# A two-network kernel: the last halves of each feed-forward in another order, its last two downs by token half, and the last norm's scale row made in another step

## The chip, the cores and the metric

The kernel runs on one core of one Trainium2 chip, as one launch. The metric is the device time of the launch in microseconds (us); less is better. Several runs were timed and their median is the figure.

## What is computed

The reference takes 256 tokens of width 1024 in f32 and sends them through two networks, one behind the other. What matters here is the feed-forward, which comes eight times, four times in each network:

```python
def swiglu_ffn(h, w_in, w_out):
    g, u = jnp.split(h @ w_in, 2, axis=-1)
    return (jax.nn.silu(g) * u) @ w_out          # 1024 -> 2816 -> 1024

def gated_post_add(x, y, g_post, gate, weight):  # first network
    return x + weight * gate[:, None, :] * rms_norm(y, g_post)

h = h + HALF * _swiglu(_rmsnorm(h, ffn1_norm[l]), ffn1_w_in[l], ffn1_w_out[l])   # second network
```

In the first network each of two layers is feed-forward, mixer (a short convolution, then attention), feed-forward; each part has a norm with shift and scale before it and the gated add behind it. The gates, shifts and scales are columns of `silu(c) @ ada_w`. In the second network each of two layers is feed-forward, mixer, feed-forward with plain norms and half adds, and the output is a last norm.

## The kernel before

**Tiles and stages.** `make_plan` (line 132) lists the stages in order: norm, ffn, post, norm, conv, ... Every weight is stored in tiles of 128 x 2048 f32 (1 MB) in the order of use. SyncE (from line 528) streams them, half a tile (512 KB) at a time, into a ring of three tiles; the load of a half waits until the half three tiles before it is done with. All of the schedule is written out by hand in five instruction streams that meet at counting semaphores.

**Halves.** f32 products are made from three matmuls of rounded values (`mm3`). For that each half tile in the ring is split: ScalarE copies it to `w_hi` with rounding (`hi`, line 1337) and VectorE subtracts that from the original into `w_lo` (`lo`, line 1908). There are three slots for split halves. So `hi` of half q waits for `half_used`, until half q-3 has been used by TensorE; `lo` of q waits for `hi` of q; TensorE waits for `lo` of q (`half_wait`), counted in `halves_left`. `advance(to)` splits, in order, what has not been split yet up to half `to`. A stage's halves are counted from `st.half`, here q.

**A feed-forward** has 66 halves. The hidden width of 2816 is 22 hidden tiles of 128. `gate_up` (line 622) of hidden tile hh uses two halves, gate and up, 24 matmuls of 256 tokens each, into one of two front banks. ScalarE applies silu to the gate (`gate`, in its `ffn`, line 1473), VectorE multiplies by the up part, casts the product to `act_hi` and subtracts to get `act_lo` (`gated`, line 2092; line 2096 is the product, 2101 the cast, 2103 the low part); `act_hi` and `act_lo` have one place for even and one for odd hidden tiles, so the cast waits until the down of hh-2 is done (`slot_free`). `down` (line 638) of hh uses one half, 12 matmuls of 512 columns (`spread`, line 601): four banks, bank b holding token half b//2 and columns half b%2, with three matmuls each. The banks 0 to 3 collect over all 22 downs; `y_sums` tells of banks 0 to 2 as each is complete and the last `half_used` tells of bank 3. In a step s of the 11 steps the order on TensorE is gate_up 2s+1, gate_up 2s+2, down 2s, down 2s+1 (`pattern`), and behind ten such steps (line 654):

```python
gate_up(st, q + 6 * FFN_STEPS - 4, HALVES - 1)     # halves 62, 63: hidden tile 21
down(st, q + 6 * FFN_STEPS - 2, HALVES - 2)        # half 64: hidden tile 20
down(st, q + 6 * FFN_STEPS - 1, HALVES - 1)        # half 65: hidden tile 21
```

In the second network's four feed-forwards the steps are turns of a hardware loop; in the first network's they are written out, since riders and rows come between. ScalarE's stream at the end is: silu of tile 21, `root_table` (line 1362, a one-element Sqrt that makes the table of Sqrt be loaded), `advance(q + 66)`. Halves 66 and 67 are the first two of the next stage.

**What follows a feed-forward.** `post` (lines 1449 and 2052): ScalarE first calls `advance(st.half + 1)`, so splits up to half 67, and then squares the four banks with their sums; VectorE multiplies bank by bank with the row of scales (line 2056), makes the inverse of the first token half's mean square (`inverse`, line 1987: lines 1990 and 1993) before bank 3's product, and adds to x. `half_add` (line 2135) on VectorE adds half of each bank to x (line 2139). Then `norm` (lines 1384 and 2001): ScalarE again `advance(st.half + 1)`, four squares of x, two roots, scaled copies; TensorE, which has been given filler matmuls (`keep_clock`, 18 behind a post and 10 behind a half add), transposes (line 596); then come the parts of h and the next stage's matmuls.

**Riders and rows.** Tiles of `ada_w` ride in the stream between those of the first network (`FFN_RIDERS`, `spaced`); VectorE reduces each at once in two passes (`modulate`, line 1937, recorded at 1946). When the scale columns of a post are complete, TensorE turns them into a row after step `ROW_STEP` of a feed-forward (`row_turn`), ScalarE copies it (`row_copy`), and GpSimd's queue writes it to memory and broadcasts it back over the partitions into `sq` (`post_row`, line 1859: DMAs at lines 1864 and 1868). There are six such rows; the sixth belongs to the post of feed-forward (1, 2), the fourth and last of the first network. Line 565 is every matmul's, line 1333 every ScalarE instruction's.

Of the kernel before, what the change touches and what calls it, by code (L numbers as in the profile page):

```python
# [14 lines left out]
P = 128  # L15
TOK = 256
# [92 lines left out]
        return self.made - 1  # L109


ROW_STEP = {0: 6, 2: 6, 3: 2, 5: FFN_STEPS - 2}


class Engines:
# [4 lines left out]


FFN_RIDERS = {(0, 0): 16, (0, 2): 16, (1, 0): 20, (1, 2): 4}
RIDER_AT = []
FILL_KS = (range(0, 3), range(3, 6), range(6, 8))

# [6 lines left out]
def make_plan():  # L132

    at = dict(tile=0, half=0, turn=0, sums=0, front=0, norm=0, pre=0, post=0, update=0, ffn=0, branch=0, scaled=0)
    plan = []

    def add(kind, **kw):
        plan.append(Stage(kind, at, **kw))

        plan[-1].after = plan[-2].kind if len(plan) > 1 else None  # L140
        writers = [st.kind for st in plan[:-1] if st.kind in ("post", "half", "resid")]
        plan[-1].x_from = writers[-1] if writers else None
        st, weights = plan[-1], USES[kind].get("tile", 0)
        st.tiles, n = [], at["tile"]
        for i in range(-1, weights):
            if i >= 0:
                st.tiles.append(n)
                n += 1
            for _ in range(st.riders.count(i)):
                RIDER_AT.append(n)  # L150
                n += 1
        for k, m in USES[kind].items():
            at[k] += m
        at["tile"] = n
        st.ada = len(RIDER_AT)

    add("ada", riders=[-1] * 6)
    for layer in range(2):
        if layer == 1:
            add("norm", mod="kv")  # L160
            add("kv", riders=spaced(8, 9))
        for i in range(3):
            add("again" if (layer, i) == (1, 0) else "norm", mod=(layer, i))
            if i != 1:
                add("ffn", riders=[0] * 2 * (layer == i == 0) + spaced(FFN_RIDERS[layer, i], FFN_TILES))
                add("post", mod=(layer, i), source="ffn")
            else:
                if layer:
                    add("nsa")
                else:  # L170
                    add("conv", riders=spaced(8, 12))
                    add("lin4", rhs="conv_y")
                add("post", mod=(layer, i), source="lin4")
    for layer in range(2):
        add("norm", mod=None, gain=f"ffn1{layer}")
        add("ffn")
        add("half")
        add("norm", mod=None, gain=f"mix{layer}")
        add("mix", layer=layer)
        add("gates", layer=layer)  # L180
        add("branch", layer=layer)
        add("lin4", rhs="u")
        add("resid")
        add("norm", mod=None, gain=f"ffn2{layer}")
        add("ffn")
        add("half")
    add("final", mod=None, gain="final")
    return plan, at
# [134 lines left out]
def build(nc, consts_d, vecs_d, c_d, x_d, last_d, cmp_d, lora_d, weights_d, row_d, out_d):  # L323
    with ExitStack() as ctx:
# [233 lines left out]
        def _(pe):  # L558
# [79 lines left out]
            def down(st, q, hh, turn=0):  # L638
# [3 lines left out]
                a = slice(hh % 2 * TOK, (hh % 2 + 1) * TOK)  # L642
                spread(q % SLOTS, act_hi[:, a], act_lo[:, a], hh == 0, hh == HALVES - 1).then_inc(half_used, 1)

            rows_made = Counter()

            def row_turn():
# [6 lines left out]
            def ffn(st):  # L654
                q = st.half
                gate_up(st, q, 0, first=True)

                def pattern(s, turn=0):
                    gate_up(st, q + 6 * s + 2, 2 * s + 1, turn)
                    gate_up(st, q + 6 * s + 4, 2 * s + 2, turn)  # L660
                    down(st, q + 6 * s + 6, 2 * s, turn)
                    down(st, q + 6 * s + 7, 2 * s + 1, turn)

                if st.riders:
                    for s in range(FFN_STEPS - 1):
                        pattern(s)
                        if ROW_STEP.get(rows_made.made) == s:
                            row_turn()
                else:
                    pattern(0)  # L670
                    with pe.Fori(0, FFN_STEPS - 2) as turn:
                        pattern(1, turn)
                gate_up(st, q + 6 * FFN_STEPS - 4, HALVES - 1)
                down(st, q + 6 * FFN_STEPS - 2, HALVES - 2)
                down(st, q + 6 * FFN_STEPS - 1, HALVES - 1)

            def linear(st, n_tiles, wait=None, first=0):

# [652 lines left out]
        def _(act):  # L1331
# [141 lines left out]
            def ffn(st):  # L1473
# [13 lines left out]
                if st.riders:  # L1487
                    for s in range(FFN_STEPS - 1):
                        gate(2 * s + 1, 6 * s + 3)
                        advance(q + 6 * s + 7)  # L1490
                        gate(2 * s + 2, 6 * s + 5)
                        advance(q + 6 * s + 11)
                        if ROW_STEP.get(rows_made.made) == s:
                            row_copy()
                else:
                    with act.Fori(0, FFN_STEPS - 1) as turn:
                        gate(1, 3, turn)
                        hi(q + 6, turn)
                        hi(q + 7, turn)
                        gate(2, 5, turn)  # L1500
                        for i in range(8, 12):
                            hi(q + i, turn)
                    at_half[0] = q + 6 * FFN_STEPS
                gate(HALVES - 1, 6 * FFN_STEPS - 3)
                root_table()
                advance(q + 6 * FFN_STEPS + 0)

# [393 lines left out]
        def _(dve):  # L1901
# [187 lines left out]
            def ffn(st):  # L2089
                q = st.half  # L2090

                def gated(hh, turn=0, slot_free=None):
                    f, h = st.front + hh, HALVES * st.ffn + hh
                    a = slice(hh % 2 * TOK, (hh % 2 + 1) * TOK)
                    dve.wait_ge(silu_ready, turn * 2 + (h + 1))
                    tt(act_t[:, a], silu_t[:, (f % 2) * TOK:(f % 2 + 1) * TOK], half(FRONT[f % 2], 1), ALU.mult  # L2096
                       ).then_inc(front_taken, 1)
                    if slot_free is not None:
                        dve.wait_ge(half_used, turn * 6 + slot_free)
                    dve.wait_ge(front_taken, turn * 2 + (f + 1))  # L2100
# [7 lines left out]
                if st.riders:  # L2108
                    for s in range(FFN_STEPS - 1):
                        gated(2 * s + 1, 0, q + 6 * s + 2)  # L2110
                        advance(q + 6 * s + 8)
                        gated(2 * s + 2, 0, q + 6 * s + 7)
                        advance(q + 6 * s + 11)
                else:
                    with dve.Fori(0, FFN_STEPS - 1) as turn:
                        gated(1, turn, q + 2)
                        lo(q + 6, turn)
                        lo(q + 7, turn)
# [2 lines left out]
                        lo(q + 9, turn)  # L2121
                        lo(q + 10, turn)
                        lo(q + 11, turn)
                    at_half[0] = q + 6 * FFN_STEPS
                gated(HALVES - 1, 0, q + 6 * FFN_STEPS - 4)
                advance(q + 6 * FFN_STEPS + 0)

            def bank_wait(st, p):
# [705 lines left out]
def weight_tiles(a):  # L2834
# [19 lines left out]
    def put_ffn(w_in, w_out):  # L2854
        for hh in range(HALVES):
            c = slice(hh * P, (hh + 1) * P)
            put(np.concatenate([w_in[:, c], w_in[:, D_FF:][:, c]], axis=1))
            if hh and (hh % 2 == 0 or hh == HALVES - 1):
                s = (hh - 1) // 2
                if hh == HALVES - 1:  # L2860
                    s = FFN_STEPS - 1
                put_flat(w_out[s * TILE_COLS:(s + 1) * TILE_COLS].reshape(2, P, D).transpose(1, 0, 2).reshape(P, 2 * D))

    def put_rows(w):
        for i in range(4):
# [87 lines left out]
```

## Time and profile before

| | us |
|---|---|
| median of 3 runs | 2502.56 |
| lowest, highest | 2501.92, 2503.19 |
| span of the profiled execution, first to last instruction | 2502.1 |
| TensorE matmuls busy | 2374.3 (95%) |
| VectorE busy | 1670.2 (67%) |
| ScalarE busy | 1186.4 (47%) |
| DMA, mean over the span | 192 GB/s |

The profile page gives no time of its own execution beside the span. Busy times are sums over the whole span, which has stages with different limits; they say which engine is loaded, not what a stage waits for. Matmuls are pipelined: a row's duration is longer than the distance to the next one's start, and the distance is what a matmul costs.

### The profile page before, as it was taken

What the parts mean: (1) busy time and instruction counts of PE and PEld (TensorE: products, weight loads), DVE (VectorE), ACT (ScalarE), POOL (GpSimd) and SP (SyncE); (2) the same over time, 40 slices, a digit from 0 to 9 for tenths busy, and PEclk for the clock granted to TensorE, in tenths of its full rate; (3) what the DMA queues carried; (4) which work ended last, traced back from release to release, by engine and by line L of the source; (5) the groups of instructions that cost most, each with busy time, mean ns of one, the idle gap of its engine ahead of it and who ended that gap; (6) DMA issues with size and microseconds to landing.
All of it is one profiled execution on the core that took longest, in us unless ns stands there. A gap on an engine that the chain in (4) does not pass through costs nothing.

```text
span 2502.1 us, 50249 instructions
## 1 busy us (share of the span) xinstructions
PE 2374.3 (95%) x19576; PEld 2222.4 (89%) x19576; DVE 1670.2 (67%) x2657; ACT 1186.4 (47%) x1779; POOL 12.2 (0%) x28
## 2 busy tenths in 40 slices
PE   4999999999999889999999998999999999999998
PEld 4998989989999768998999998899999999888998
DVE  6777977777788766666556575665565575856555
ACT  4445354453444565445446563554454465636443
POOL 0000000000000000000000000000000000000000
PEclk9999999999999999999999999999999999999999
DMA  8886868867788314664555342455555553404553
GB/s 327 285 282 218 288 250 284 282 214 280 262 311 307 113 52 153 205 220 156 187 183 180 122 130 68 137 173 185 185 169 185 184 169 110 151 30 160 193 186 123
DMA packets 130450, 481.63 MB, mean 192 GB/s; under 512 B 14608, under 2 KB 14656, under 8 KB 129776
## 3 DMA queue, kind: packets, MB, share of 16 engines
q1 hardware_dynamic: 128448, 468.36, 55.4%
q0 software_dynamic: 1840, 10.93, 1.2%
q8 instruction: 124, 2.03, 0.3%
q14 instruction: 38, 0.31, 0.0%
HBM read 478.15 MB, written 1.07 MB: 192 GB/s over the span
## 4 chain that ended last, share of the span: by engine, by line
PE 52%; issue 35%; DVE 5%; ACT 5%; DMA 2%; POOL 0%; DVEq 0%; SPq 0%; ACTq 0%; POOLq 0%
PE bank L565 51%; ACT w_hi L1333 2%; DMA ring<-weights 1%; DVE w_lo L1912 1%; ACT work L1333 1%; ACT sq L1333 1%; PE bank L596 1%; DVE y L1946 1%; ACT L1333 1%; DMA rows<-row 0%; PE bank L1149 0%; DVE work L2372 0%; DVE sq L2721 0%; DVE work L2719 0%; DVE work L2161 0%
## 5 line engine op out<-in xcount | busy, mean ns | idle before, releaser
L1912 DVE TENSOR_TENSOR w_lo<-ring,w_hi 128x1024 fp32r<-128x1024 f32 x715 | 870.7, 1223 | 586.8 <-ACT w_hi L1333 580.9
L565 PE MATMUL bank<-h_hi,w_hi 128*128 128x256 f32 x3896 | 1117.3, 287 | 32.2 <-DVE w_lo L1912 16.5
L1333 ACT ACTIVATE w_hi<-ring 128x1024 fp32r<-128x1024 f32 x726 | 764.8, 1057 | 789.5 <-PE bank L565 712.2
L565 PE MATMUL bank<-h_lo,w_hi 128*128 128x256 f32 x3896 | 1106.8, 284 | 0.0
L565 PE MATMUL bank<-h_hi,w_lo 128*128 128x256 f32 x3896 | 1106.5, 284 | 0.0
L565 PEld LDWEIGHTS bank<-h_hi,w_hi 128*128 128x128 f32 x3896 | 751.1, 193 | 46.4 <-issue 26.4
L565 PEld LDWEIGHTS bank<-h_lo,w_hi 128*128 128x128 f32 x3896 | 751.3, 193 | 3.5
L565 PEld LDWEIGHTS bank<-h_hi,w_lo 128*128 128x128 f32 x3896 | 750.8, 193 | 0.1
L565 PE MATMUL bank<-w_hi,act_hi 128*128 128x512 f32 x704 | 275.0, 391 | 0.0
L565 PE MATMUL bank<-w_lo,act_hi 128*128 128x512 f32 x704 | 274.9, 391 | 0.0
L565 PE MATMUL bank<-w_hi,act_lo 128*128 128x512 f32 x704 | 273.9, 389 | 0.0
L1333 ACT ACTIVATE silu_t<-bank 128x256 f32<-128x256 f32 x176 | 67.6, 384 | 299.8 <-PE bank L565 299.7
L1946 DVE CUSTOM_DVE_ANT_0 y<-ring,v_first 128x1024 f32<-128x1024 f32 x160 | 189.3, 1220 | 14.3 <-DMA ring<-weights 14.0
L565 PEld LDWEIGHTS bank<-w_hi,act_lo 128*128 128x128 f32 x704 | 132.2, 188 | 28.1
L565 PEld LDWEIGHTS bank<-w_hi,act_hi 128*128 128x128 f32 x704 | 132.5, 188 | 25.2
L565 PEld LDWEIGHTS bank<-w_lo,act_hi 128*128 128x128 f32 x704 | 132.5, 188 | 24.1
L2096 DVE TENSOR_TENSOR act_t<-silu_t,bank 128x256 f32<-128x256 f32 x176 | 73.4, 417 | 64.8 <-ACT silu_t L1333 64.7
L565 PE MATMUL bank<-w_hi,h_hi 128*128 128x128 f32 (+1 forms) x320 | 105.4, 329 | 11.6 <-DVE w_lo L1912 7.7
L565 PE MATMUL bank<-work 64*64 64x64 f32 (+9 forms) x2452 | 108.5, 250 | 7.7 <-issue 2.0
L565 PEld LDWEIGHTS bank<-work 64*64 64x64 f32 (+6 forms) x2452 | 85.6, 140 | 28.5 <-issue 15.9
L565 PE MATMUL bank<-w_hi,h_lo 128*128 128x128 f32 (+1 forms) x320 | 103.2, 323 | 0.0
L565 PE MATMUL bank<-w_lo,h_hi 128*128 128x128 f32 (+1 forms) x320 | 103.2, 323 | 0.0
(216 smaller groups left out, 1746.5 us busy)
## 6 DMA issues: line engine op xcount, KB each, us to landing
ring<-weights SPq DMA_DIRECT2D x886, 512.0 KB, 4.8
work<-cmp POOLq DMA_DIRECT2D x1, 4096.0 KB, 14.2
sq<-rows POOLq DMA_DIRECT2D x6, 512.0 KB, 6.4
work<-lora POOLq DMA_DIRECT2D x2, 1024.0 KB, 5.0
x<-x_in SPq DMA_DIRECT2D x1, 1024.0 KB, 11.4
out<-y SPq DMA_DIRECT2D x2, 512.0 KB, 2.6
const_sb<-consts SPq DMA_DIRECT2D x1, 854.0 KB, 13.0
const_sb<-consts POOLq DMA_DIRECT2D x1, 726.0 KB, 7.2
```

The costliest lines, as they stand in the source:

```text
L565: return nc.tensor.matmul(out, lhsT, rhs, start=start, stop=stop, skip_group_check=skip)
L596: ins = nc.tensor.transpose(chunk(st, j)[:, t * P:(t + 1) * P], xs[:, 2 * t + o, j % 4 * P:(j % 4 + 1) * P], K("ident"))
L1333: return nc.scalar.activation(out, in_, f, bias=bias, scale=scale, **kw)
L1912: tt(w_lo[q % SLOTS][:, :], ring[n % RING][:, c * HALF:(c + 1) * HALF], w_hi[q % SLOTS][:, :].bitcast(F32), ALU.subtract).then_inc(halves_ ...
L1946: ins = nc.vector.tensor_tensor_reduce(out=y[:, g * D:(g + 1) * D], in0=w[:, g, :], in1=cond[:, :], scale=1.0, scalar=0.0, op0=ALU.mult, o ...
L2096: tt(act_t[:, a], silu_t[:, (f % 2) * TOK:(f % 2 + 1) * TOK], half(FRONT[f % 2], 1), ALU.mult).then_inc(front_taken, 1)
```

## The change

At the end of each feed-forward the halves come in another order: down 18 (half 60), gate and up of tile 21 (61, 62), down 19 (63), and then tiles 20 and 21 (64, 65) together in `last_downs`: first the first token half (banks 0 and 1) with both tiles, then the second (banks 2 and 3) with both. Half 64 counts as used when its second token half is done. The weights are stored in that order. The loops of the second network have one turn less, and the last step is written out. ScalarE advances to half 64 before tile 21's silu in place of 65; VectorE splits half 65 between the product and the cast of tile 21. Apart from that, the four riders of feed-forward (1, 2) come at its tiles 4, 8, 12, 16 (they were at 6, 13, 19, 26), and the sixth row is turned after step 6 in place of step 9.

```diff
--- before.py
+++ after.py
@@ -109,7 +109,7 @@
         return self.made - 1
 
 
-ROW_STEP = {0: 6, 2: 6, 3: 2, 5: FFN_STEPS - 2}
+ROW_STEP = {0: 6, 2: 6, 3: 2, 5: 6}
 
 
 class Engines:
@@ -120,6 +120,7 @@
 
 
 FFN_RIDERS = {(0, 0): 16, (0, 2): 16, (1, 0): 20, (1, 2): 4}
+RIDERS_AT = {(1, 2): [4, 8, 12, 16]}
 RIDER_AT = []
 FILL_KS = (range(0, 3), range(3, 6), range(6, 8))
 
@@ -162,7 +163,7 @@
         for i in range(3):
             add("again" if (layer, i) == (1, 0) else "norm", mod=(layer, i))
             if i != 1:
-                add("ffn", riders=[0] * 2 * (layer == i == 0) + spaced(FFN_RIDERS[layer, i], FFN_TILES))
+                add("ffn", riders=[0] * 2 * (layer == i == 0) + (RIDERS_AT.get((layer, i)) or spaced(FFN_RIDERS[layer, i], FFN_TILES)))
                 add("post", mod=(layer, i), source="ffn")
             else:
                 if layer:
@@ -642,6 +643,23 @@
                 a = slice(hh % 2 * TOK, (hh % 2 + 1) * TOK)
                 spread(q % SLOTS, act_hi[:, a], act_lo[:, a], hh == 0, hh == HALVES - 1).then_inc(half_used, 1)
 
+            def last_downs(st, q):
+
+                for t in range(2):
+                    ts = slice(t * P, (t + 1) * P)
+                    for i in range(2):
+                        if t == 0:
+                            half_wait(q + i)
+                            pe.wait_ge(hidden_ready, HALVES * st.ffn + HALVES - 1 + i)
+                        w, a = (q + i) % SLOTS, slice(i * TOK + t * P, i * TOK + (t + 1) * P)
+                        for c in range(2):
+                            o = slice(c * 512, (c + 1) * 512)
+                            ins = mm3(bank[2 * t + c][:, :], act_hi[:, a], act_lo[:, a], w_hi[w][:, o], w_lo[w][:, o], False, i == 1)
+                            if i and 2 * t + c < 3:
+                                ins.then_inc(y_sums, 1)
+                        if t:
+                            ins.then_inc(half_used, 1)
+
             rows_made = Counter()
 
             def row_turn():
@@ -662,17 +680,21 @@
                     down(st, q + 6 * s + 7, 2 * s + 1, turn)
 
                 if st.riders:
-                    for s in range(FFN_STEPS - 1):
+                    for s in range(FFN_STEPS - 2):
                         pattern(s)
                         if ROW_STEP.get(rows_made.made) == s:
                             row_turn()
                 else:
                     pattern(0)
-                    with pe.Fori(0, FFN_STEPS - 2) as turn:
+                    with pe.Fori(0, FFN_STEPS - 3) as turn:
                         pattern(1, turn)
-                gate_up(st, q + 6 * FFN_STEPS - 4, HALVES - 1)
-                down(st, q + 6 * FFN_STEPS - 2, HALVES - 2)
-                down(st, q + 6 * FFN_STEPS - 1, HALVES - 1)
+                s = FFN_STEPS - 2
+                for hh in (HALVES - 3, HALVES - 2):
+                    gate_up(st, q + 6 * s + 2 + 2 * (hh - 2 * s - 1), hh)
+                down(st, q + 6 * s + 6, HALVES - 4)
+                gate_up(st, q + 6 * s + 7, HALVES - 1)
+                down(st, q + 6 * s + 9, HALVES - 3)
+                last_downs(st, q + 6 * s + 10)
 
             def linear(st, n_tiles, wait=None, first=0):
 
@@ -1489,19 +1511,24 @@
                         gate(2 * s + 1, 6 * s + 3)
                         advance(q + 6 * s + 7)
                         gate(2 * s + 2, 6 * s + 5)
-                        advance(q + 6 * s + 11)
+                        advance(q + 6 * s + (11 if s < FFN_STEPS - 2 else 10))
                         if ROW_STEP.get(rows_made.made) == s:
                             row_copy()
                 else:
-                    with act.Fori(0, FFN_STEPS - 1) as turn:
+                    with act.Fori(0, FFN_STEPS - 2) as turn:
                         gate(1, 3, turn)
                         hi(q + 6, turn)
                         hi(q + 7, turn)
                         gate(2, 5, turn)
                         for i in range(8, 12):
                             hi(q + i, turn)
-                    at_half[0] = q + 6 * FFN_STEPS
-                gate(HALVES - 1, 6 * FFN_STEPS - 3)
+                    at_half[0] = q + 6 * FFN_STEPS - 6
+                    s = FFN_STEPS - 2
+                    gate(2 * s + 1, 6 * s + 3)
+                    advance(q + 6 * s + 7)
+                    gate(2 * s + 2, 6 * s + 5)
+                    advance(q + 6 * s + 10)
+                gate(HALVES - 1, 6 * FFN_STEPS - 4)
                 root_table()
                 advance(q + 6 * FFN_STEPS + 0)
 
@@ -2089,12 +2116,14 @@
             def ffn(st):
                 q = st.half
 
-                def gated(hh, turn=0, slot_free=None):
+                def gated(hh, turn=0, slot_free=None, between=None):
                     f, h = st.front + hh, HALVES * st.ffn + hh
                     a = slice(hh % 2 * TOK, (hh % 2 + 1) * TOK)
                     dve.wait_ge(silu_ready, turn * 2 + (h + 1))
                     tt(act_t[:, a], silu_t[:, (f % 2) * TOK:(f % 2 + 1) * TOK], half(FRONT[f % 2], 1), ALU.mult
                        ).then_inc(front_taken, 1)
+                    if between is not None:
+                        advance(between)
                     if slot_free is not None:
                         dve.wait_ge(half_used, turn * 6 + slot_free)
                     dve.wait_ge(front_taken, turn * 2 + (f + 1))
@@ -2110,9 +2139,9 @@
                         gated(2 * s + 1, 0, q + 6 * s + 2)
                         advance(q + 6 * s + 8)
                         gated(2 * s + 2, 0, q + 6 * s + 7)
-                        advance(q + 6 * s + 11)
+                        advance(q + 6 * s + (11 if s < FFN_STEPS - 2 else 10))
                 else:
-                    with dve.Fori(0, FFN_STEPS - 1) as turn:
+                    with dve.Fori(0, FFN_STEPS - 2) as turn:
                         gated(1, turn, q + 2)
                         lo(q + 6, turn)
                         lo(q + 7, turn)
@@ -2121,8 +2150,13 @@
                         lo(q + 9, turn)
                         lo(q + 10, turn)
                         lo(q + 11, turn)
-                    at_half[0] = q + 6 * FFN_STEPS
-                gated(HALVES - 1, 0, q + 6 * FFN_STEPS - 4)
+                    at_half[0] = q + 6 * FFN_STEPS - 6
+                    s = FFN_STEPS - 2
+                    gated(2 * s + 1, 0, q + 6 * s + 2)
+                    advance(q + 6 * s + 8)
+                    gated(2 * s + 2, 0, q + 6 * s + 7)
+                    advance(q + 6 * s + 10)
+                gated(HALVES - 1, 0, q + 6 * FFN_STEPS - 2, between=q + 6 * FFN_STEPS - 1)
                 advance(q + 6 * FFN_STEPS + 0)
 
             def bank_wait(st, p):
@@ -2854,12 +2888,21 @@
     def put_ffn(w_in, w_out):
         for hh in range(HALVES):
             c = slice(hh * P, (hh + 1) * P)
-            put(np.concatenate([w_in[:, c], w_in[:, D_FF:][:, c]], axis=1))
-            if hh and (hh % 2 == 0 or hh == HALVES - 1):
+            if hh < HALVES - 1:
+                put(np.concatenate([w_in[:, c], w_in[:, D_FF:][:, c]], axis=1))
+            if hh and hh % 2 == 0 and hh < HALVES - 2:
                 s = (hh - 1) // 2
-                if hh == HALVES - 1:
-                    s = FFN_STEPS - 1
                 put_flat(w_out[s * TILE_COLS:(s + 1) * TILE_COLS].reshape(2, P, D).transpose(1, 0, 2).reshape(P, 2 * D))
+
+        def column(w):
+            return w[:, D_FF - P:D_FF].reshape(KC, P, P).transpose(1, 0, 2).reshape(P, D)
+
+        def rows_of(hh):
+            return w_out[hh * P:(hh + 1) * P]
+
+        put_flat(np.concatenate([rows_of(HALVES - 4), column(w_in[:, 0:D_FF])], axis=1))
+        put_flat(np.concatenate([column(w_in[:, D_FF:]), rows_of(HALVES - 3)], axis=1))
+        put_flat(np.concatenate([rows_of(HALVES - 2), rows_of(HALVES - 1)], axis=1))
 
     def put_rows(w):
         for i in range(4):
```

## Rows read from the trace of the kernel before

**Rows 1.** Stretches: PE, PEld, DVE, ACT, POOL busy, PEclk, DMA share, GB/s; page's groups.

```profile
58.00:227.00 169.00, 169.00 (x1177) 158.47 (x1176) 127.27 (x188) 70.98 (x83) 1.20 (x3) 1.00 0.85 287
...
L565 PE MATMUL bank<-w_hi,act_hi 128*128 128x512 f32 x704 | 275.0, 391 | 0.0
```

**Rows 2.** Timeline of PE, first feed-forward's end: start, us, instruction, [idle before <-releaser].

```profile
216.19 0.39 PE L565 MATMUL bank<-w_hi,act_lo 128*128 128x512 f32 x1
...
222.05 0.28 PE L565 MATMUL bank<-h_hi,w_lo 128*128 128x256 f32 x1
222.17 0.40 PE L565 MATMUL bank<-w_hi,act_hi 128*128 128x512 f32 x1
...
227.41 0.40 PE L565 MATMUL bank<-w_hi,act_lo 128*128 128x512 f32 x1
...
234.34 2.96 PE L596 MATMUL bank<-const_sb,work 128*128 128x128 f32 x16 [2.52 <-ACT work L1333]
```

**Rows 3.** Timeline of ACT, the same end.

```profile
216.67 1.06 ACT L1333 ACTIVATE w_hi<-ring 128x1024 fp32r<-128x1024 f32 x1 [1.66 <-PE bank L565]
...
222.37 0.38 ACT L1333 ACTIVATE silu_t<-bank 128x256 f32<-128x256 f32 x1 [1.76 <-PE bank L565]
222.77 1.28 ACT L1333 ACT_TABLE_LOAD   x1
...
224.17 2.06 ACT L1333 ACTIVATE w_hi<-ring 128x1024 fp32r<-128x1024 f32 x2
227.11 0.60 ACT L1333 ACTIVATE sq<-bank 128x512 f32<-128x512 f32 x1 [0.87 <-DVE y L2056]
```

**Rows 4.** Timeline of DVE, the same end.

```profile
223.31 0.29 DVE L2101 CAST act_hi<-act_t 128x256 fp32r<-128x256 f32 x1
223.63 0.43 DVE L2103 TENSOR_TENSOR act_lo<-act_t,act_hi 128x256 fp32r<-128x256 f32 x1
225.25 1.23 DVE L1912 TENSOR_TENSOR w_lo<-ring,w_hi 128x1024 fp32r<-128x1024 f32 x1 [1.19 <-ACT w_hi L1333]
226.39 1.88 DVE L2056 TENSOR_TENSOR y<-bank,sq 128x512 f32<-128x512 f32 x3
228.43 0.21 DVE L1990 TENSOR_SCALAR small<-small 128x1 f32<-128x1 f32 x1 [0.16 <-ACT sq L1333]
```

**Rows 5.** Timeline of PE, DVE and ACT, end of the fifth feed-forward (half add).

```profile
1342.53 0.40 PE L565 MATMUL bank<-w_hi,act_lo 128*128 128x512 f32 x1
...
1341.52 2.47 DVE L2139 SCALAR_TENSOR_TENSOR x<-bank,x 128x512 f32<-128x512 f32 x4
...
1342.23 0.63 ACT L1333 ACTIVATE sq<-x 128x512 f32<-128x512 f32 x1 [0.87 <-DVE x L2139]
...
1344.70 0.19 ACT L1333 ACTIVATE small<-small 128x1 f32<-128x1 f32 x1
```

**Rows 6.** Timeline of PE and DVE, end of the fourth feed-forward (last post).

```profile
1142.99 0.40 PE L565 MATMUL bank<-w_hi,act_lo 128*128 128x512 f32 x1
...
1151.80 3.65 PE L596 MATMUL bank<-const_sb,work 128*128 128x128 f32 x16 [4.40 <-ACT work L1333]
...
1143.86 1.89 DVE L2056 TENSOR_TENSOR y<-bank,sq 128x512 f32<-128x512 f32 x3 [1.80 <-DMA sq<-rows]
1145.90 0.21 DVE L1990 TENSOR_SCALAR small<-small 128x1 f32<-128x1 f32 x1 [0.16 <-ACT sq L1333]
```

**Rows 7.** Timeline of ACT, end of the last feed-forward.

```profile
2493.22 0.63 ACT L1333 ACTIVATE sq<-x 128x512 f32<-128x512 f32 x1 [2.25 <-DVE x L2139]
```

**Rows 8.** Timeline of DVE and PE, in the linear layer behind the convolution.

```profile
323.68 2.36 DVE L1912 TENSOR_TENSOR w_lo<-ring,w_hi 128x1024 fp32r<-128x1024 f32 x2 [0.61 <-ACT w_hi L1333]
...
324.96 0.50 PE L565 MATMUL bank<-w_hi,h_hi 128*128 128x512 f32 x1 [1.91 <-DVE w_lo L1912]
```

**Rows 9.** Stretches around the transposes of two norms, columns as in rows 1.

```profile
234.30:237.00 2.70, 2.66 (x17) 2.56 (x17) 2.52 (x6) 2.26 (x5) 0.00 (x0) 0.69 0.02 8
...
1151.80:1153.50 1.70, 1.70 (x8) 1.70 (x9) 1.46 (x3) 0.93 (x2) 0.00 (x0) 0.50 0.00 0
```

## The prediction

> **What bounds the kernel now.** I first asked, by stretches of the span, whether TensorE ever waits inside a feed-forward. From 58 to 227 us it is busy 169.00 of 169.00 us, with the DMA engines busy 0.85 of the time and 16 rider tiles in the stream; and on the page the down matmuls of all eight feed-forwards (704 = 8x22x4 in each of three forms) have 0.0 us of idle time before them [rows 1]. So the feed-forwards are TensorE's alone, and nothing can be gained inside them except by fewer matmuls. Time is lost only behind them, where TensorE has nothing but filler until the norm's transposes: four ends are followed by a gated add ("post"), three by a plain half add and a norm, the last by a half add and the output. What the change can move is (a) that waiting, (b) TensorE's unbroken run before it.
>
> I then read the end of the first feed-forward engine by engine. Call G the start of the last gate/up matmul (222.05) and L that of the last down matmul (227.41). The 24 down matmuls from 222.17 start 0.228 us apart, and the transposes come at L+6.9 [rows 2]. ScalarE starts the last silu at G+0.32, then reloads its table and issues the small Sqrt, and at G+2.12 copies halves 66 and 67 (the next stage's) in 2.06 us; then it waits for the first product of the post and squares it at L-0.30 [rows 3]. VectorE has the last hidden tile ready at 223.63+0.43 = G+2.01; it is needed at G+0.12+12x0.228 = G+2.86, with 0.85 us to spare. It then subtracts half 66 (225.25), starts on the banks only at 226.39, and the norm's chain goes on with the first token half's sum of squares at 228.43 = L+1.02, released by ScalarE's square; only then comes bank 3's product [rows 4]. At a half add x of bank 0 starts at L-1.01, ScalarE squares from L-0.30 on without a break, and its root follows at 1344.70 = L+2.17: the four squares are the chain there [rows 5]. At the fourth post the row of scales is late: the first product waits 1.80 us for it and starts at L+0.87, and the sum of squares stands at L+2.91 in place of L+1.02 [rows 6]. One row stands for each kind of end; the others repeat it to 0.02 us (eight ends for the silu, load and hidden tile, three posts, three half adds).
>
> **The change, part by part.** New times are G' and L'.
>
> *Order of halves.* Was: down 18, down 19, gate/up 21, down 20, down 21. Is: down 18, gate/up 21, down 19, then downs 20 and 21 by token half. The number of matmuls stays: 0. Silu and hidden tile 20 keep their places, down 18 still follows gate/up 20, and the slots for halves 61 to 64 come free a group or more ahead: 0.
>
> *Hidden tile 21 and half 65.* Before, half 65 was copied during gate/up 21, ahead of the silu. Now its slot is the one that gate/up 21's second half uses, so its copy comes behind silu, table load and Sqrt, where half 66 stands now: it starts at G'+2.12 [rows 3]. The subtraction starts 1.08 after such a copy (225.25 against 224.17 [rows 3, 4]) at G'+3.20, and the next VectorE instruction 1.14 later (226.39 against 225.25 [rows 4]) at G'+4.34. The code puts this subtraction between the product and the cast of hidden tile 21, so the cast (0.32 to the next, 223.31 to 223.63) and the low part (0.43) end at G'+5.09 [rows 4]. The other wait queued there, for the act_hi place that down 19 reads, ends at about G'+0.12+11x0.228+0.48 = G'+3.1 and is covered. TensorE restarts 0.06 us after the releasing subtraction (the first of two, 2.36-1.14 = 1.22 from 323.68; the matmul at 324.96 [rows 8]), so at G'+5.15. It gets there early: down 19 (12 matmuls), then tile 20 of the first token half (6): G'+0.12+18x0.228 = G'+4.22. **Stall 0.93 us** in each of eight feed-forwards: **+7.4**. Bounds 0.85 and 1.05 each (0 to 0.15 us for the restart). Nothing covers it, since all later work hangs on these matmuls. Half 66's subtraction is queued behind too, with over 2 us to spare before the banks.
>
> Between the start of the table load and the copy the rows have 1.40 us (222.77 to 224.17), the small Sqrt included [rows 3]. The Trainium skill (ScalarE: Activation LUTs, "What ACT_TABLE_LOAD costs") gives 1283 ns for the load and about 1380 ns of drain on top, for every switch to another set. By the row the stall is 0.93, by the page it would be 2.3; the trace bears the load out and shows no drain here.
>
> *Downs by token half.* Banks 0 and 1 are complete after matmuls 9 and 12 of 24 instead of 15 and 18, 1.37 us earlier; banks 2 and 3 as before (21, 24). VectorE's first products come earlier; that by itself could shorten the post. But the weights of tile 20 are given back after matmul 18 rather than 12, and ScalarE's copy of half 67, which waits for that, stands ahead of all squares in its queue. A copy starts 0.48 us after a down group's last matmul starts (216.67 against 216.19 [rows 2, 3]): L'-6x0.228+0.48 = L'-0.89. Two copies take 2.06 and one 1.06, so the follower starts 1.00 later: first square at L'+0.11, against L-0.30. In the post the sum of squares comes 1.32 after that (228.43-227.11 [rows 3, 4]): L'+1.43 against L+1.02. In the half add the root comes 2.47 after it (1344.70-1342.23 [rows 5]): L'+2.58 against L+2.17; x of bank 3 is there by L'+0.4+0.6 and does not decide. **+0.41 each**, at three posts and three half adds: **+2.5**. Bounds 0.35 and 0.46 (follower at 0.95 to 1.05). At the last feed-forward no half is left to copy; ScalarE waits 2.25 us for x there [rows 7]: 0.
>
> *The last norm's scale row.* Its column turn moves from step 9 to step 6 of a feed-forward (a step is 96 gate/up and 24 down matmuls, 96x0.12+24x0.228 = 17 us), and its riders end at tile 16, not 26. The row lands some 50 us sooner. What is late next is the copy of half 67: L'+1.43 in place of L+2.91 [rows 6]: **-1.5**. The riders come every 4 tiles; 16 of them in 33 tiles cost TensorE nothing [rows 1], so four cost nothing. The row's two DMAs pass through POOL's queue, which holds nothing else there; SP's queue holds the same halves in another order: 0. Row transpose, row copy and the riders' VectorE work move and are covered as now.
>
> *Loops.* In the four feed-forwards without riders one more turn of the loop is written out. The down matmuls have no idle time in either form [rows 1]: 0, bounds -0.1 and +0.1 each.
>
> **Sum:** 7.4 + 2.5 - 1.5 = +8.4 us, against the profiled execution with its span of 2502.1. The median of the runs, 2502.56, is 0.5 above that, and I add to the median: **2511.0**.
>
> One cost is bounded only: TensorE's clock. While the norm's transposes run, the granted clock is 0.69 at the first end, and 0.50, which is 1.2 GHz, at the fourth [rows 9], after 2.52 us and 4.40 us of standing idle; the 16 transposes take 2.96 and 3.65 us [rows 2, 6]. With 0.4 us more idle time three posts may lose up to 0.7 each, and the fourth may win 0.7. I take 0 and keep -1 and +2.
>
> **Rivals.**
> 1. *No stall* (0.10). If hidden tile 21 were ready by G'+4.2, 2.5-1.5 = +1.0 is left: 2503.6, no change. Against it: three durations that repeat at every end would have to be 0.9 us shorter in sum.
> 2. *Faster* (0.08). The earlier banks shorten the chain, because half 67 is copied early enough, by L'-1.3, not to hold up the squares, and nothing stalls. Then the post's sum of squares goes by bank 2's product (L-3x0.228+0.40, plus 1.88/3: L+0.35, 0.67 earlier, at the fourth 2.56), the half add's root by bank 3 (L+0.4+0.6+0.6, 0.5 earlier): -3x0.67-3x0.5-2.56 = -6.1, 2496.5. For it: VectorE does start late today [rows 4]. Against: the copy waits for a count that comes 1.37 us before L', so it can't start by then.
> 3. *The table switch holds its queue twice as long* (0.02), 1.28 more each: +10.2 on the forecast, 2521. Rows 3 speak against it. The Trainium skill's page (ScalarE: Activation LUTs, "What ACT_TABLE_LOAD costs") is what speaks for it.
> 4. *Clock* (0.06). The longer waits let the clock fall earlier behind several ends: +2 to +4 on the forecast, 2514.
>
> The forecast keeps 0.74. Its own range is 8.4 with -0.6 and +0.9 (stall), -0.4 and +0.3 (squares), -1 and +2 (clock), -0.4 and +0.4 (loops), -0.6 and +0.6 (runs): not all at once, 2508 to 2514. To leave out no more than 2 in 10 it is stretched towards rivals 1 and 4: **2506 to 2515**. A measurement of this kernel tells 0.2%, 5.0 us, from no change. Slower: forecast, 3 and 4, 0.82; within: rival 1, 0.10; faster: rival 2, 0.08.
>
> **What would show it.** In the profile after: TensorE idle 0.9 us for VectorE's act_lo among the last 24 down matmuls, at eight places; half 65 copied right behind the Sqrt; half 67's copy starting 0.9 us before the last down matmul, and squares straight behind it; sum of squares at L'+1.4 in all four posts, root at L'+2.6 at three half adds; no wait for the row. I am wrong if act_lo is ready before TensorE asks, or if squares start before L'.

## The result and the profile after

The changed kernel takes 2513.14 us (median of 8 runs, 2509.28 to 2517.22) against 2503.35 for the kernel before (8 runs, 2500.59 to 2508.38). The ratio of the two is 1.0035, with a 95% interval of 1.0024 to 1.0046: slower by 8.8 us, between 6.0 and 11.5. The forecast was +8.4 (2511.0, with a range of 2506 to 2515). The profiled execution's span is 2514.7 us, 12.6 more than before; that single execution lies at the upper end of its runs, so I read the places of the change and not the two spans.

The wait list of the changed kernel has a line that the one before had not, and the page's down matmuls no longer stand at 0.0 [rows 1]. First the wait list: who waited for whom, us in total, times, longest.

```profile
PE bank L566 <- DVE act_lo L2132: 6.8, 8, 0.8
```

Then the page's group of the same matmuls, with idle time last.

```profile
L566 PE MATMUL bank<-w_hi,act_hi 128*128 128x512 f32 x704 | 275.7, 392 | 6.8 <-DVE act_lo L2132 6.8
```

Eight waits, one per feed-forward. G and L stand for the starts of the last gate/up and the last down matmul of a feed-forward in the kernel before, G' and L' for the same two in a changed kernel. At the first end G' = 220.38 and L' = 229.59 (timeline of TensorE):

```profile
220.38 0.28 PE L566 MATMUL bank<-h_hi,w_lo 128*128 128x256 f32 x1
...
224.38 0.39 PE L566 MATMUL bank<-w_hi,act_lo 128*128 128x512 f32 x1
225.61 0.47 PE L566 MATMUL bank<-w_hi,act_hi 128*128 128x512 f32 x1 [0.85 <-DVE act_lo L2132]
225.92 0.40 PE L566 MATMUL bank<-w_lo,act_hi 128*128 128x512 f32 x1
...
229.59 0.40 PE L566 MATMUL bank<-w_hi,act_lo 128*128 128x512 f32 x1
...
236.88 2.80 PE L597 MATMUL bank<-const_sb,work 128*128 128x128 f32 x16 [2.87 <-ACT work L1355]
```

The distance at the wait is 225.61-224.38 = 1.23 in place of 0.23, so 1.00 is lost there; the "0.85" is what is left when the pipeline's end of the matmul before is counted as busy. The first matmuls behind it are further apart (0.31, 0.24, 0.23), which loses another 0.10. From first to last down the feed-forward takes 170.53 us where it took 169.39, and all eight are 1.13 longer. ScalarE's and VectorE's timelines at the same place:

```profile
220.70 0.39 ACT L1355 ACTIVATE silu_t<-bank 128x256 f32<-128x256 f32 x1 [1.75 <-PE bank L566]
221.10 1.28 ACT L1355 ACT_TABLE_LOAD   x1
222.40 0.20 ACT L1355 ACTIVATE small<-const_sb 128x1 f32<-128x1 f32 x1
222.51 2.06 ACT L1355 ACTIVATE w_hi<-ring 128x1024 fp32r<-128x1024 f32 x2
...
228.72 1.06 ACT L1355 ACTIVATE w_hi<-ring 128x1024 fp32r<-128x1024 f32 x1 [4.15 <-PE bank L566]
229.69 0.58 ACT L1355 ACTIVATE sq<-bank 128x512 f32<-128x512 f32 x1
```

```profile
223.58 1.22 DVE L1939 TENSOR_TENSOR w_lo<-ring,w_hi 128x1024 fp32r<-128x1024 f32 x1 [2.04 <-ACT w_hi L1355]
224.72 0.28 DVE L2130 CAST act_hi<-act_t 128x256 fp32r<-128x256 f32 x1
225.04 0.42 DVE L2132 TENSOR_TENSOR act_lo<-act_t,act_hi 128x256 fp32r<-128x256 f32 x1
225.38 1.22 DVE L1939 TENSOR_TENSOR w_lo<-ring,w_hi 128x1024 fp32r<-128x1024 f32 x1
226.66 1.31 DVE L2083 TENSOR_TENSOR y<-bank,sq 128x512 f32<-128x512 f32 x2
229.34 0.69 DVE L2083 TENSOR_TENSOR y<-bank,sq 128x512 f32<-128x512 f32 x1 [1.37 <-PE bank L566]
230.97 0.21 DVE L2017 TENSOR_SCALAR small<-small 128x1 f32<-128x1 f32 x1 [0.94 <-ACT sq L1355]
```

Half 65 is copied at G'+2.13, its subtraction starts at G'+3.20, the cast at G'+4.34, act_lo ends at G'+5.08. Half 67's copy starts at L'-0.87, the first square at L'+0.10, the sum of squares at L'+1.38 where it was L+1.02 [rows 4]. VectorE has banks 0 and 1 multiplied 1.6 us before L' and then waits twice, 1.37 and 0.94 us: the early banks are there and nobody uses them.

The timelines of TensorE at the fourth end and at the first half add, and ScalarE's root of the latter:

```profile
1149.74 0.40 PE L566 MATMUL bank<-w_hi,act_lo 128*128 128x512 f32 x1
1149.98 4.18 PE L566 MATMUL bank<-const_sb 128*128 128x128 f32 x36
1157.02 3.65 PE L597 MATMUL bank<-const_sb,work 128*128 128x128 f32 x16 [2.86 <-ACT work L1355]
1160.32 0.56 PE L566 MATMUL bank<-h_hi,w_hi 128*128 128x256 f32 x1
...
1349.27 0.40 PE L566 MATMUL bank<-w_hi,act_lo 128*128 128x512 f32 x1
...
1352.90 2.05 PE L597 MATMUL bank<-const_sb,work 128*128 128x128 f32 x16 [0.99 <-ACT work L1355]
...
1351.81 0.18 ACT L1355 ACTIVATE small<-small 128x1 f32<-128x1 f32 x1
```

The row no longer waits, and the transposes start at L'+7.28 in place of L+8.81 [rows 6]. The half add's root is at L'+2.54 against L+2.17 [rows 5].

At the third post the timeline of TensorE looks different, and it does so in the kernel before as well (L = 814.44, transposes at 821.81). Here L' = 819.94:

```profile
820.26 7.12 PE L566 MATMUL bank<-work 128*60 128x256 f32 x64
827.31 1.97 PE L597 MATMUL bank<-const_sb,work 128*128 128x128 f32 x16
```

These 64 matmuls (`compress`, the compression of the attention's blocks) stand where the other posts have filler, and the transposes follow them without idle time at L'+7.37. The sum of squares is 0.36 later at this post too, but the transposes don't start later for it.

This table has the time from the last down matmul to the first matmul of the next stage ("gap"), and the length of the first network's feed-forwards, read from the TensorE timelines of every kernel (us). Each ratio is against runs of the kernel before taken beside it:

| kernel | down to down | post 1 | post 2 | post 3 | post 4 | half adds (3) | ratio to before, 95% |
|---|---|---|---|---|---|---|---|
| before | 169.39 | 9.54 | 10.13 | 9.88 | 12.11 | 5.28 | |
| changed | 170.53 | 9.88 | 9.88 | 9.88 | 10.58 | 5.65 | 1.0035 [1.0024, 1.0046] |
| e1, half 65 first | 169.39 | 10.09 | 10.38 | 9.87 | 10.45 | 5.65 | 1.0004 [0.9995, 1.0013] |
| e6, split behind | 170.33 | 10.44 | 9.87 | 9.88 | 10.52 | 5.65 | 1.0034 [1.0022, 1.0046] |
| e2, squares first | 170.50 | 8.85 | 8.85 | 9.87 | 8.28 | 4.90 | 1.0021 [1.0007, 1.0034] |
| e3, e1 and e2 | 169.39 | 8.85 | 9.01 | 9.87 | 9.15 | 4.90 | 0.9978 [0.9969, 0.9987] |
| e5, whole downs | 169.39 | 9.02 | 9.48 | 9.87 | 8.45 | 4.90 | 0.9977 [0.9968, 0.9986] |
| e7, e3 with whole downs | 169.39 | 9.62 | 10.08 | 9.88 | 9.34 | 5.70 | 0.9996 [0.9987, 1.0005] |
| e4, row only | 169.39 | 9.53 | 9.53 | 9.88 | 10.14 | 5.28 | 0.9990 [0.9981, 0.9999] |
| e8, e4 and half 66 first | 169.39 | 9.03 | 9.29 | 9.88 | 9.42 | 4.90 | 0.9975 [0.9965, 0.9985] |

### The profile page after: what moved, and what is told of

It is laid out like the page before. It is cut to its first block, busy times and chain, and to the rows that moved or that the text cites. A ratio compares the mean times of both kernels' runs of the same rounds, so it can differ in the third digit from the quotient of the medians.

```text
span 2514.7 us, 50151 instructions
## 1 busy us (share of the span) xinstructions
PE 2382.6 (95%) x19576; PEld 2227.1 (89%) x19576; DVE 1671.7 (66%) x2657; ACT 1186.3 (47%) x1779; POOL 12.2 (0%) x28
## 3 DMA queue, kind: packets, MB, share of 16 engines
HBM read 478.15 MB, written 1.07 MB: 191 GB/s over the span
## 4 chain that ended last, share of the span: by engine, by line
PE 77%; DVE 9%; ACT 8%; issue 5%; DMA 1%; DVEq 0%; ACTq 0%; SPq 0%
PE bank L566 75%; ACT w_hi L1355 3%; ACT work L1355 2%; DVE w_lo L1939 2%; DVE y L1973 1%; ACT sq L1355 1%; DMA ring<-weights 1%; PE bank L597 1%; ACT L1355 1%; ACT h_hi L1355 0%; PE bank L1171 0%; DVE work L2286 0%; DVE work L2227 0%; DVE work L2195 0%; DVE work L2406 0%
```

## The experiments

**e1: copy half 65 ahead of the table load.** In the changed kernel:

```diff
                 gate(HALVES - 1, 6 * FFN_STEPS - 4)
+                advance(q + 6 * FFN_STEPS - 1)
                 root_table()
```

> The changed kernel, with one line more: ScalarE copies half 65 straight behind tile 21's silu, ahead of the table load. Theory A (the stall is ScalarE's late copy behind the table switch): the copy starts 0.4 us after the silu, its subtraction ends by G'+3.0, the cast then waits only for down 19, act_lo is ready by G'+3.9 and TensorE asks at G'+4.2: no idle time before the w_hi,act_hi matmuls (it was 6.8 us in eight), every feed-forward back to 169.4 us (it was 170.5); the kernel 9.0 us faster than the changed one, 0.2 us slower than the kernel before, ratio to it 1.000. Theory B (the two-tile interleave or the slot given back late is what stalls or lengthens the downs): feed-forwards stay at 170.5 us, ratio stays 1.0035. The half adds' gap of 5.65 us stays in both.

Timelines of ScalarE and VectorE, first end:

```profile
219.16 0.38 ACT L1355 ACTIVATE silu_t<-bank 128x256 f32<-128x256 f32 x1 [1.75 <-PE bank L566]
219.44 1.05 ACT L1355 ACTIVATE w_hi<-ring 128x1024 fp32r<-128x1024 f32 x1
220.51 1.28 ACT L1355 ACT_TABLE_LOAD   x1
...
221.91 0.29 DVE L2131 CAST act_hi<-act_t 128x256 fp32r<-128x256 f32 x1 [0.16 <-PE bank L566]
```

and the page's group of the down matmuls:

```profile
L566 PE MATMUL bank<-w_hi,act_hi 128*128 128x512 f32 x704 | 275.2, 391 | 0.0
```

The copy now starts 0.28 after the silu's start, the cast waits for TensorE (down 19) alone, and the downs are at 0.0 again. The ratio falls from 1.0035 to 1.0004, 7.8 us; the 9.0 expected lies inside the intervals. The half adds' gap stays at 5.65. Theory A stands, B falls: the interleave of two tiles costs nothing by itself on TensorE (feed-forward 169.39 us).

**e6: VectorE splits half 65 behind hidden tile 21.** Edit: the argument `between=...` left out. Half 65 is then subtracted by the `advance` behind `gated`.

> The changed kernel, with VectorE subtracting half 65 behind hidden tile 21 and not between its product and its cast. Theory A: act_lo is ready by G'+3.9, but the subtraction of half 65 then runs from about G'+3.9 to 5.1, and TensorE's stall stays near 0.95 us and is now released by w_lo; ratio 1.003 to 1.0035. Rival (it is VectorE's order, the split put in front of the cast, that stalls TensorE): no stall, ratio 1.000.

Timelines of VectorE and TensorE, first end (the last matmul ahead of the wait starts at 222.78):

```profile
221.84 0.29 DVE L2130 CAST act_hi<-act_t 128x256 fp32r<-128x256 f32 x1 [1.91 <-PE bank L566]
222.17 0.43 DVE L2132 TENSOR_TENSOR act_lo<-act_t,act_hi 128x256 fp32r<-128x256 f32 x1
222.51 2.35 DVE L1939 TENSOR_TENSOR w_lo<-ring,w_hi 128x1024 fp32r<-128x1024 f32 x2
...
223.79 0.50 PE L566 MATMUL bank<-w_hi,act_hi 128*128 128x512 f32 x1 [0.62 <-DVE w_lo L1939]
```

The stall changes its releaser, from act_lo to w_lo, as expected, and shrinks from 1.00 to 0.78 (223.79 less 222.78, the start before it, less 0.23), where 0.95 was expected. So VectorE's order alone is worth 0.2 us of the stall, and ScalarE's (e1) all of it. Two pieces of work (the copy with its subtraction, and cast with low part) meet behind the table load, and both have to be done.

**e2: squares of banks 0 and 1 ahead of half 67's copy.** In ScalarE's `post` (for a feed-forward), and the same in `norm` behind a half add:

```diff
-                advance(st.half + 1)
                 for p in range(4):
+                    if p == 2:
+                        advance(st.half + 1)
                     act.wait_ge(z_ready, 4 * st.post + p + 1)
                     square(st, p, bank[p][:, :])
```

> The changed kernel, with ScalarE copying half 67 between the second and the third square (in the four posts and the three norms behind a half add) and not ahead of all four. The stall of 1.0 us stays. Theory A (the copy of half 67 holds up the squares): squares of banks 0 and 1 are done before L'; in the posts the sum of squares comes at about L'+0.45 (it was L'+1.38), released by VectorE's own bank 2 product, at the half adds the root at about L'+1.75 (it was L'+2.54). 0.9 us less at four posts, 0.8 less at three half adds: 6.1 us faster than the changed kernel, ratio to the kernel before 1.001. Rival (the chain behind the banks goes by bank 3 alone, and the early squares bring nothing): gaps unchanged, ratio 1.0035.

Timelines of ScalarE and VectorE at the first end, where L' is 228.97:

```profile
226.79 0.60 ACT L1355 ACTIVATE sq<-bank 128x512 f32<-128x512 f32 x1 [2.81 <-DVE y L2089]
...
227.40 0.60 ACT L1355 ACTIVATE sq<-bank 128x512 f32<-128x512 f32 x1
...
228.09 1.06 ACT L1355 ACTIVATE w_hi<-ring 128x1024 fp32r<-128x1024 f32 x1
...
228.72 0.69 DVE L2089 TENSOR_TENSOR y<-bank,sq 128x512 f32<-128x512 f32 x1 [1.35 <-PE bank L566]
229.32 0.20 DVE L2023 TENSOR_SCALAR small<-small 128x1 f32<-128x1 f32 x1
```

The squares are through before the copy, and the sum of squares stands at L'+0.35 (expected 0.45), right behind bank 2's product. The half adds' gap falls by 0.75, the first two posts' by 1.03, the fourth's by 2.3. Its transposes start 1.03 earlier like the others, and the other 1.27 us are the clock (last section). The third post's gap does not move, where the expectation counted four posts. By the table that is 6.6 us, without the clock 5.3. The two ratios differ by 3.5 us and their intervals leave that open from -0.9 to 7.9, so the size rests on the traces, and on e3.

**e3: both edits.**

> The changed kernel with both edits: half 65 copied ahead of the table load, half 67 between the second and the third square. Theory A, by its terms: no stall (-9.0 against the changed kernel) and the shorter chains (-6.1), so -15.1 against it and -6.3 against the kernel before: ratio 0.9975. If the two terms share a cause, less than their sum: ratio between 0.998 and 1.000.

0.9978, which is -5.5 us (-7.8 to -3.3), with -6.3 expected. The two terms add up: no stall, as in e1, and the starts of the transposes of e2 within 0.01 us (L'+6.26 at a post, L'+2.88 at a half add). Only the clock differs at posts 2 and 4.

**e5: the last two downs as whole tiles.** In the changed kernel:

```diff
-                last_downs(st, q + 6 * s + 10)
+                down(st, q + 6 * s + 10, HALVES - 2)
+                down(st, q + 6 * s + 11, HALVES - 1)
```

> The changed kernel, but with the last two downs as whole tiles one after the other, not by token half; the order of halves, the late copy of half 65 and the row stay. Theory A: tile 21 is asked for 24 matmuls (5.6 us) after G', act_lo is ready at G'+5.1, so no stall; half 64 is given back after 12 matmuls, so half 67 is copied at L'-2.3, the squares are as early as before: gaps of 5.3 us at the half adds and 9.5 to 10.1 at the first three posts, about 10.2 at the fourth. In all the kernel before less 1.9 us for the row: ratio 0.9993. Theory B' (the order gate/up 21 before down 19 with its late copy costs by itself): stalls of some 1 us remain and the ratio is 1.003.

No stall, as expected, but 5.8 us faster than before where 1.9 was expected. VectorE's timeline at the first end, with L' at 227.77:

```profile
224.35 0.42 DVE L2133 TENSOR_TENSOR act_lo<-act_t,act_hi 128x256 fp32r<-128x256 f32 x1
224.69 1.22 DVE L1940 TENSOR_TENSOR w_lo<-ring,w_hi 128x1024 fp32r<-128x1024 f32 x1
226.23 1.98 DVE L2084 TENSOR_TENSOR y<-bank,sq 128x512 f32<-128x512 f32 x3 [0.31 <-PE bank L566]
228.28 0.21 DVE L2018 TENSOR_SCALAR small<-small 128x1 f32<-128x1 f32 x1
```

Since gate/up 21 ends one down earlier, the whole tail of ScalarE and VectorE (table, halves 65 and 66) lies earlier against L'. Half 66's subtraction, which stood in front of bank 0 before (it ended 0.9 us before L [rows 4]), now ends 1.9 us before L'. Bank 0's product starts at L'-1.54 and waits for TensorE, not the other way round, and the sum of squares comes at L'+0.51 in place of L+1.02.

**e4: the row alone**, in the kernel before: `ROW_STEP` and the riders' tiles as in the change.

> The kernel before with only the riders of feed-forward (1, 2) at its tiles 4, 8, 12, 16 and the sixth row turned after step 6. The row's wait of 1.80 us goes, the sum of squares at the fourth post comes at L+1.02, and the gap there is 10.2 us in place of 12.11: -1.9 us, ratio 0.9993. Rival (the clock behind that gap is also better): up to -2.6.

The fourth gap falls by 1.97 (1.9 expected) and the ratio is 0.9990, -2.5 us (-4.8 to -0.3). The other gaps are as before, but for the second (9.53 for 10.13), where only the clock differs: both start their transposes at L+6.93, and these take 3.44 us before and 2.05 here.

**e7: e3 with whole downs.**

> The kernel of the two edits (half 65 copied ahead of the table load, half 67 between the second and third square), but with the last two downs as whole tiles. It asks what the token halves are worth once nothing stands in their way. Theory C (nothing: with whole downs the sum of squares is held by bank 2's product in any case): sum of squares at L'+0.4 to +0.5, gaps of 4.9 us at the half adds and about 9.0 at the first two posts as with token halves, ratio to the kernel before within 0.1% of 0.9978. Rival (the earlier banks 0 and 1 do carry the gain): the sum of squares later than L'+0.9, ratio 0.999 or more.

Theory C fell. The rival's ratio (0.999 or more) came, but not by its way: the sum of squares is at L'+0.51 as C said, yet the transposes start 0.8 us later than in e3, at L'+7.03 at the posts and L'+3.68 at the half adds. ScalarE's timeline at the first half add, with L' at 1336.55:

```profile
1336.34 0.63 ACT L1356 ACTIVATE sq<-x 128x512 f32<-128x512 f32 x1
...
1336.97 1.04 ACT L1356 ACTIVATE w_hi<-ring 128x1024 fp32r<-128x1024 f32 x1
1337.92 0.61 ACT L1356 ACTIVATE sq<-x 128x512 f32<-128x512 f32 x1
```

With whole downs ScalarE has its free time ahead of the first square, and the slot for half 67 is free by L'-2.2, when e5 copies it. Put between the second and third square, the copy runs from L'+0.4 to L'+1.4, when squares are due. By token halves the free time lies between the second and third square. Each order has its own place for the copy.

**e8: the old order, with half 66 copied ahead of the table load, and the row.** In the kernel before, with e4's edit:

```diff
-                root_table()
                 advance(q + 6 * FFN_STEPS + 0)
+                root_table()
```

> The kernel before with the row's edit and, at the end of each feed-forward, half 66 copied by ScalarE ahead of the table load; the order of halves and the downs stay as they were. Theory D (what the whole-downs run gained beyond the row came from taking half 66's subtraction out from in front of bank 0 on VectorE): the subtraction starts near G+2.1, y of bank 0 starts by L-1.5, the sum of squares comes at L+0.5 in place of L+1.02 and the half add's root at L+1.8 in place of L+2.17, gaps 9.0 and 4.9 us, ratio 0.9978 as there. Rival (it came from the new order of the halves itself): ratio 0.999, as with the row alone.

Timeline of VectorE at the first end, where L is 228.10 and G 222.74:

```profile
224.68 1.22 DVE L1913 TENSOR_TENSOR w_lo<-ring,w_hi 128x1024 fp32r<-128x1024 f32 x1
226.56 1.98 DVE L2057 TENSOR_TENSOR y<-bank,sq 128x512 f32<-128x512 f32 x3 [0.67 <-PE bank L566]
228.62 0.21 DVE L1991 TENSOR_SCALAR small<-small 128x1 f32<-128x1 f32 x1
```

Half 66 is subtracted from G+1.94, bank 0's product waits for TensorE and starts at L-1.54, the sum of squares stands at L+0.52, the half add's root at L+1.79. With gaps of 9.03 and 4.90 and a ratio of 0.9975 theory D holds. Neither the new order nor the token halves are needed for this gain; two lines in another order and the earlier row give -6.3 us. e3, e5 and e8 can't be told apart by time. All three beat both kernels. By the start of the transposes, which leaves the clock out, e3 with its token halves is 0.17 us ahead of e5 and e8 at posts 1, 2 and 4 (L'+6.26 for 6.43) and level at the half adds (2.88 for 2.87).

## Why the prediction was right

**Stall.** Predicted 0.93 us in each of eight, +7.4. Measured 1.00 at the wait and about 0.12 behind it, 8x1.13 = +9.0. Its parts were right to 0.01 us up to act_lo's end. Two sizes were small: TensorE restarts 0.15 us after act_lo ends, not 0.06 (in e6, where w_lo is the releaser, it is 0.06 again; why the two differ is open), and it takes three matmuls to come back to 0.228, which I had not counted. e1 shows the cause, e6 that the order on VectorE is the lesser part. With half 65 copied early the feed-forwards with one loop turn less are as long as before (169.28 us from first to last down in the second network, e1 and before), so the loops' term is 0 as said.

**Downs by token half.** Predicted +0.41 at six places, +2.5. At the three half adds it is +0.37 each. At the first three posts the sum of squares moves by 0.36, but only posts 1 and 2 start their transposes 0.36 later. At post 3 the gap is 9.87 or 9.88 in all ten kernels: there the compression matmuls of the attention set the end. This term failed in its count: I took three posts for alike without opening the third's TensorE. It is 3x0.37 + 2x0.36 = +1.8, of which post 2 shows nothing, since its transposes took 3.44 us before and 2.05 after, at a granted clock of 0.51 and 1.00 (gap 10.13 to 9.88). That half 67's copy is what holds the squares up is shown by e2.

**Row.** Predicted -1.5; the gap at post 4 fell by 1.53. Late next was the copy of half 67, as said; where that copy is early, as in the old order, the row alone gives 1.97 (e4).

**Sum.** By the table: 9.0 + 0.1 (posts 1 to 3: +0.34, -0.25, 0) + 1.1 - 1.5 = +8.7, and the ratio says +8.8. That the total is met to 0.4 us owes something to luck: the stall was taken 1.6 too small, the squares (with the clock at post 2) 1.3 too large.

**Clock.** Taken as 0, with rival 4 for more. The waits before the transposes of posts 1 and 2 grew from 2.52 to 2.87 us, and the transposes took 2.80 and 2.05 us in place of 2.96 and 3.44; at post 4 the wait fell from 4.40 to 2.86 and they take 3.65 as before. The longer waits did not bring the lower clock here, and the last section shows why single ends say little on this.

**What the prediction missed** did not show in the total: the new order alone is a gain. It says of half 66's subtraction that it has over 2 us to spare before the banks, and prices the earlier banks as a rival. In the changed kernel the subtraction ends at 226.60 and bank 0's product follows at 226.66, so nothing is spare for bank 0; it is only bank 2 that has time. In the kernel before the same subtraction held the banks up: e5 shows 0.5 us at a post and 0.38 at a half add for taking it out of the way, which the token halves of the changed kernel then give away through ScalarE's queue. e8 shows that an earlier copy of half 66 does the same in the old order. Rival 2 had its size nearly right and its condition wrong for this kernel: the sum of squares at L+0.35 is what e2 and e3 show once half 67's copy is out of the way.

**The table load.** It starts at 221.10, the Sqrt 1.30 later and the copy behind it at 222.51, 1.41 after the load; in e1 a copy stands ahead of the load, and the load starts 1.07 after the copy does, the copy's own length (1.05). So ScalarE stands still neither before nor after the load of 1.28 us. Rival 3 asked for a stall 1.28 us longer than 0.93; 1.00 was measured, and it falls. The Trainium skill (ScalarE: Activation LUTs, "What ACT_TABLE_LOAD costs") gives about 1380 ns of drain on top of the load for a switch to another set. This trace has the load and shows no such drain; the stall that the prediction worked out by the page, an estimate, was 2.3 us.

## What to carry to other kernels

An operation that waits for a slot and stands ahead of the critical ones in an in-order queue sets their time: when buffers come back later, look at what is queued behind the copy that waits for them. Doing half of a result early pays only if the consumer's queue is free to take it: here the copy stood in front of it, and with the copy out of the way it brought 0.17 us at three ends. Before work is reordered on the bound engine, see whether two lines in a helper's stream give the same: here they did.

## What the runs showed of the hardware

The fourth post's transposes start at L'+6.42 in both e5 and e8, after the same 2.00 us of idle time, yet take 2.05 and 3.35 us, and the first matmul of the next stage comes 8.45 and 9.42 after L'. The timeline of TensorE in e5, and the stretch of the same time (length and busy times of the engines PE, PEld, DVE, ACT, POOL, then granted clock, DMA share, GB/s):

```profile
1153.14 2.05 PE L597 MATMUL bank<-const_sb,work 128*128 128x128 f32 x16 [2.00 <-ACT work L1356]
```

```profile
1153.10:1155.20 2.10, 2.06 (x17) 1.77 (x17) 2.08 (x5) 1.78 (x5) 0.00 (x0) 1.00 0.00 0
```

The same two views of e8:

```profile
1148.48 3.35 PE L597 MATMUL bank<-const_sb,work 128*128 128x128 f32 x16 [2.00 <-ACT work L1334]
```

```profile
1148.50:1151.50 3.00, 3.00 (x17) 2.87 (x17) 2.92 (x7) 2.17 (x6) 0.00 (x0) 0.55 0.09 23
```

In e5 the granted clock stayed at 1.00 (2.4 GHz); in e8 it was still 1.00 at the end of the wait and 0.50 (1.2 GHz) from 1149.00 on, half a microsecond into the transposes. Both waits follow the same 36 filler matmuls in 4.18 us. Nor does the length of the wait order the other kernels: behind 1.84 us the fourth post's transposes take 2.05 in e2 and 3.24 in e3, behind 2.87 us the changed kernel has 2.80 at its first post and 2.05 at its second. So one end can differ by 1 us or more with the same wait before it. Gaps of single profiles should be compared by the start of the transposes, which repeats to 0.02 us at posts 1, 2 and 4 of a kernel that has no wait for the row, and not by their end. Why the clock falls in one and not in the other stays open.
